# Sparse-attention logits as two products in the two row halves of the array, keys reloaded in four pieces

### What is the reference?

```python
q = rms_norm(q.reshape(B, T, DSA_HEADS, DSA_HD), g_q)      # 8 heads of 64
k = rms_norm(k.reshape(B, T, DSA_HEADS, DSA_HD), g_k)
_, sel = lax.top_k(score, 256)                             # the indexer's keys
logits = jnp.einsum('bqhd,bqkhd->bhqk', qb, kg) * (DSA_HD ** -0.5)
logits = logits - slopes[None, :, None, None] * dist[:, None]
p = jax.nn.softmax(logits, axis=-1)
out = jnp.einsum('bhqk,bqkhd->bqhd', p, vg)
...
def step(S, inp):                                          # DeltaNet, one chunk
    v_new = u_ - jnp.einsum('bhcd,bhde->bhce', w_, S)
    o = jnp.einsum('bhcd,bhde->bhce', qd, S) + jnp.einsum('bhij,bhje->bhie', qk_, v_new)
    S = S * l_[..., None, None] + jnp.einsum('bhcd,bhce->bhde', kd, v_new)
...
m = rms_norm(mem, g_mem[l])                                # memory rows
```

### Which lines change?

The two products of a head's logits are issued back to back, one on the array's rows 0 to 63 with keys 0 to 511, the other on rows 64 to 127 with keys 512 to 1023. For this the keys lie in SBUF with the first 512 keys of all heads in the upper 64 partitions and the others in the lower 64, and are loaded in four transfers of 512 KB, each behind one weight unit, in place of one transfer of 2 MB. Each head's queries have to be in both halves, so 16 products with the identity take the place of 4 transposes, and ScalarE copies 8 tiles in place of 4. The queries' tile is now gB, so the row g_xattn is loaded to gB later, after the last head's lmax. The memory rows come back behind the first two memory units, no longer between two earlier weight units.

```diff
-    between[26] = [("logits_0", 0)]
-    between[27] = [("logits", 0)]
+    between[26] = [("logits", 0)]
...
         if h + 1 < SH:
-            add("logits_0", h + 1)
+            add("logits", h + 1)
         if not last:
             add("s", c)
         if c >= 14:
             add("out", c)
-        if h + 1 < SH:
-            add("logits", h + 1)
...
-        qD = at("qD", [P, 4, P], 194)
+        qD = gB[:, :].rearrange("p (h c) -> p h c", c=P)
-        kD2 = at("kD2", [P, 4, SEQ], 79)
+        kD2 = at("kD2", [P, SH, BANK], 79)
...
-                elif n == AT["g", 2]:
-                    sp.wait_ge(unit_done, AT["g", 11] + 1)
-                    sp.wait_ge(m_rows, 16)
-                    for t in range(2):
-                        sp.dma_start(M0[t], m_dram[:, t * D:(t + 1) * D].rearrange("p (a c) -> p a c", a=4)).then_inc(m_rows, 16)
+                elif n in (AT["mem", 0], AT["mem", 1]):
+                    t = UNITS[n][1]
+                    if t == 0:
+                        sp.wait_ge(unit_done, AT["g", 11] + 1)
+                        sp.wait_ge(m_rows, 16)
+                    sp.dma_start(M0[t], m_dram[:, t * D:(t + 1) * D].rearrange("p (a c) -> p a c", a=4)).then_inc(m_rows, 16)
...
-            sp.wait_ge(masked, 1)
-            sp.dma_start(gB[:, :], g_xattn[0:1, :].to_broadcast([P, D])).then_inc(g_in, 16)
-            sp.dma_start(negdist[:, :], g_ffn[0:1, :].to_broadcast([P, D])).then_inc(row_in, 16)
             sp.wait_ge(m_tr, 4)
             sp.wait_ge(d_out, 32)
             for n in range(N_MEMORY + RING, N_WO + RING):
                 load(n)
-                if n == N_MEMORY + 5:
-                    sp.dma_start(kD2[:, :, :].rearrange("p a t -> p (a t)"), kd_dram[:, :]).then_inc(d_in, 16)
+                if N_KEYS <= n < N_KEYS + 4:     # N_KEYS = N_WO - 2
+                    half, par = divmod(n - N_KEYS, 2)
+                    src = kd_dram[SD * par:SD * (par + 1), :].rearrange("p (a t) -> p a t", t=SEQ)
+                    dst = kD2[SD * half:SD * (half + 1), :, :].rearrange("p (a l) t -> p a l t", l=2)
+                    sp.dma_start(dst[:, :, par, :], src[:, :, half * BANK:(half + 1) * BANK]).then_inc(d_in, 16)
+            sp.wait_ge(masked, 1)
+            sp.dma_start(negdist[:, :], g_ffn[0:1, :].to_broadcast([P, D])).then_inc(row_in, 16)
+            sp.wait_ge(d_in, 64)
...
             sp.wait_ge(lw, SH)
             sp.dma_start(Xo[:, :], xw[OWN * P:SEQ, :]).then_inc(xo_in, 16)
+            sp.dma_start(gB[:, :], g_xattn[0:1, :].to_broadcast([P, D])).then_inc(g_in, 16)
...
             def dq_transposes():
-                for j in range(4):
-                    mm = pe.transpose(ps[:, 6, j * P:(j + 1) * P], dqS[:, j * P:(j + 1) * P], ident[:, :])
+                for h in range(SH):
+                    for r in (0, SD):
+                        mm = pe.matmul(ps[r:r + SD, 6 + h // 4, h % 4 * P:(h % 4 + 1) * P], dqS[:, h * SD:(h + 1) * SD], ident[:, :],
+                                       start=True, stop=True)
...
+            def logits(h):
...
+                for half in range(2):
+                    r = slice(SD * half, SD * (half + 1))
+                    mm = pe.matmul(ps[:, half, :], qD[r, h, :], kD2[r, h, :], start=True, stop=True)
+                mm.then_inc(lg, 1)
...
             def dq_tr_():
-                for a in range(4):
-                    ins = act.activation(qD[:, a, :], ps[:, 6, a * P:(a + 1) * P], ACT.Copy, scale=cols_t[:, 56 + a:57 + a])
+                for h in range(SH):
+                    ins = act.activation(qD[:, h, :], ps[:, 6 + h // 4, h % 4 * P:(h % 4 + 1) * P], ACT.Copy,
+                                         scale=cols_t[:, 56 + h:57 + h])
```

More of the change, by code:

```diff
@@ L59 @@
 N_WO = len(UNITS)
+N_KEYS = N_WO - 2
 WO_ORDER = [4, 5, 6, 7, 0, 1, 2, 3]
@@ L489, in build_layer @@
         xmax, xsum, xrec = (small(x, 8) for x in ("xmax", "xsum", "xrec"))
-        cols_t = small("cols_t", 60)
+        cols_t = small("cols_t", 64)
         stage = small("stage", P)
@@ L796, in _ @@
                 load(n)
-                if n == N_MEMORY + 5:
-                    sp.dma_start(kD2[:, :, :].rearrange("p a t -> p (a t)"), kd_dram[:, :]).then_inc(d_in, 16)
+                if N_KEYS <= n < N_KEYS + 4:
[6 more added lines that the diff above has]
+            sp.wait_ge(d_in, 64)
             sp.wait_ge(unit_done, AT["mem", 7] + 1)
-            sp.wait_ge(d_in, 16)
             sp.dma_start(vD2[:, :, :].rearrange("p t c -> p (t c)"), vd_dram[:, :]).then_inc(d_in, 16)
@@ L1289, in chunk_out @@
                 mm.then_inc(p0_out[0], 1)
-            def logits_0(h):
+            def logits(h):
                 if h:
@@ L1297, in logits_0 @@
                     pe.wait_ge(dq_tev, 1)
[L1298 to L1306, removed]
+                    pe.wait_ge(d_in, 64)
+                for half in range(2):
+                    r = slice(SD * half, SD * (half + 1))
+                    mm = pe.matmul(ps[:, half, :], qD[r, h, :], kD2[r, h, :], start=True, stop=True)
+                mm.then_inc(lg, 1)
             def probs(h):
@@ L1326, in values @@
                     pe.wait_ge(p1_read[0], P1_NO[2, "z5"])
-                    pe.wait_ge(d_in, 32)
+                    pe.wait_ge(d_in, 80)
                 for t in range(TT // 2 * part, TT // 2 * (part + 1)):
@@ L1510, in _ @@
                  "dq_tr": dq_transposes, "z_tr": z_transposes, "prep": prep, "ks": from_keys, "v": new_v, "s": to_state, "qs": from_state,
-                 "out": chunk_out, "logits_0": logits_0, "logits": logits, "probs": probs, "values": values, "dsa_sum": dsa_sum, "mem_tr": mem_tr,
+                 "out": chunk_out, "logits": logits, "probs": probs, "values": values, "dsa_sum": dsa_sum, "mem_tr": mem_tr,
                  "mem_half": mem_half, "unit_mem": unit_mem, "mem_k_tr": mem_k_tr, "unit_wo": unit_wo, "gdn_out": gdn_out, "residual": residual, "norm": norm, "unit_xq": unit_xq,
@@ L1603, in small_tr @@
                 for h in range(SH):
-                    r = slice(SD * (h % 2), SD * (h % 2 + 1))
-                    act.activation(cols_t[r, 56 + h // 2:57 + h // 2], ps[r, 6, 305:306], ACT.Copy,
-                                   scale=SD ** -0.5 * 2.0 ** (h + 1))
+                    act.activation(cols_t[:, 56 + h:57 + h], ps[:, 6, 305:306], ACT.Copy, scale=SD ** -0.5 * 2.0 ** (h + 1))
                 alink(act.activation(cols_t[:, 53:54], ps[:, 6, 307:308], ACT.Copy, scale=GD ** -0.5))
```

### What did one profiled run look like?

One profiled execution on the slowest core, in us unless ns is written; L12 is line 12 of the kernel. 1 busy time (PEld: TensorE's weight loads), 2 busy tenths in 40 slices (PEclk: granted clock), 3 DMA queues, 4 the chain that ended last, 5 costly groups with the idle time before them and its releaser, 6 DMA issues.

```text
span 581.1 us, 13456 instructions; the slowest of 8 cores (573.6 to 581.1 us)
## 1 busy us (share of the span) xinstructions
PE 552.2 (95%) x5742; PEld 453.0 (78%) x5742; DVE 388.0 (67%) x617; ACT 346.5 (60%) x543; POOL 57.9 (10%) x118
## 2 busy tenths in 40 slices
PE   8899999999999999999977989989999999999997
PEld 6798797689998888777777767756767778888885
DVE  4972727793234666977769635664556868999994
ACT  5862666567987778333464222233347859888782
POOL 3077000000002000710000001012110000000000
PEclk9999999999999999999989999998999999999999
DMA  7942411018438112221450832030082997999980
GB/s 230 312 136 78 143 37 37 1 37 254 146 109 254 36 38 74 73 74 38 104 191 3 248 118 76 18 131 1 2 289 74 295 359 267 305 340 337 310 322 36
DMA packets 22971, 86.19 MB, mean 148 GB/s; under 512 B 2764, under 2 KB 3839, under 8 KB 22272
## 3 DMA queue, kind: packets, MB, share of 16 engines
q1 hardware_dynamic: 22912, 85.34, 45.7%
HBM read 79.56 MB, written 5.77 MB: 147 GB/s over the span
## 4 chain that ended last, share of the span: by engine, by line
PE 79%; DVE 9%; ACT 5%; issue 4%; DMA 2%; SPq 0%; ACTq 0%; DVEq 0%
PE ps L923 20%; PE ps L925 19%; PE ps L924 19%; PE ps L1168 3%; PE ps L1306 3%; PE ps L1065 2%; PE ps L1271 2%; DMA X<-xw 2%; ACT WS L1518 2%; DVE xn L1870 1%; PE ps L1331 1%; PE ps L1107 1%; PE ps L1248 1%; PE ps L1262 1%; PE ps L1319 1%
## 5 line engine op out<-in xcount | busy, mean ns | idle before, releaser
L1847 DVE TENSOR_TENSOR WS<-WR,WS 128x1024 fp32r<-128x1024 f32 (+1 forms) x127 | 152.4, 1225 | 70.5 <-ACT WS L1518 66.3
L1518 ACT ACTIVATE WS<-WR 128x1024 fp32r<-128x1024 f32 (+1 forms) x127 | 132.2, 1054 | 61.3 <-PE ps L925 55.3
L923 PE MATMUL ps<-WS,HS 128*128 128x256 f32 (+1 forms) x288 | 86.5, 300 | 1.2 <-ACT relu L1617 0.7
L925 PE MATMUL ps<-WS,HS 128*128 128x256 f32 (+1 forms) x288 | 84.9, 295 | 0.0
L924 PE MATMUL ps<-WS,HS 128*128 128x256 f32 (+1 forms) x288 | 84.8, 295 | 0.0
L923 PE MATMUL ps<-HS,WS 128*128 128x512 f32 (+2 forms) x176 | 68.5, 389 | 2.5 <-issue 2.5
L925 PE MATMUL ps<-HS,WS 128*128 128x512 f32 (+2 forms) x176 | 65.6, 373 | 0.0
L924 PE MATMUL ps<-HS,WS 128*128 128x512 f32 (+2 forms) x176 | 65.6, 373 | 0.0
L923 PEld LDWEIGHTS ps<-WS,HS 128*128 128x128 f32 x288 | 55.0, 191 | 4.0 <-DVE WS L1847 1.2
L925 PEld LDWEIGHTS ps<-WS,HS 128*128 128x128 f32 x288 | 55.0, 191 | 1.4
L924 PEld LDWEIGHTS ps<-WS,HS 128*128 128x128 f32 x288 | 55.1, 191 | 1.2
(11 more groups left out here) (352 smaller groups left out, 1032.4 us busy)
## 6 DMA issues: line engine op xcount, KB each, us to landing
WR<-weights SPq DMA_DIRECT2D x126, 512.0 KB, 9.8
X<-xw SPq DMA_DIRECT2D x8, 512.0 KB, 11.2
kd_spill<-kD SPq DMA_DIRECT2D x1, 2048.0 KB, 12.2
vd_spill<-vD SPq DMA_DIRECT2D x1, 2048.0 KB, 9.9
kD<-kd_spill SPq DMA_DIRECT2D x1, 2048.0 KB, 16.3
vD<-vd_spill SPq DMA_DIRECT2D x1, 2048.0 KB, 8.4
M_in<-mem SPq DMA_DIRECT2D x2, 512.0 KB, 6.1
mem_spill<-M_in SPq DMA_DIRECT2D x1, 1024.0 KB, 9.5
```

What stands on the lines that cost most here:

```text
L923: pe.matmul(acc, lhs[1], rhs[0], start=start, stop=False, skip_group_check=True)
L925: return pe.matmul(acc, lhs[0], rhs[0], start=False, stop=stop, skip_group_check=True)
L1518: return act.activation(dst, src, ACT.Copy, **kw)
L1847: dve.tensor_tensor(s[:, 1, 0:cols], WR[raw_slot(n)][:, 0:cols], s[:, 0, 0:cols].bitcast(F32), ALU.subtract).then_inc(lo_made, 1)
```

### How fast was the old version?

| what | before |
|---|---|
| time, median of 3 | 582.1 us |
| the profiled execution's own time; span of its slowest core (core 1) | 582.77 us; 581.1 us |
| spans of the 8 cores | 573.6 to 581.1 us |
| TensorE busy | 552.2 us (95%) |
| VectorE, ScalarE, GpSimd busy | 388.0 (67%), 346.5 (60%), 57.9 us (10%) |
| chain that ended last | TensorE 79%, VectorE 9%, ScalarE 5%, issue 4%, DMA 2% |
| logits products (L1306): first start to last start | 384.6 to 427.1 us, 32 records, two for each product |
| reload of the keys: 2048 KB, issue to landing | 16.3 us |
| reload of the memory rows: 2 x 512 KB, issue to landing | 6.3 us |

### Faster or slower?

Slower: a run takes 0.8% more time than it did.

The changed kernel takes 588.1 us (median of six runs, 585.8 to 589.3), the kernel before 582.7 us beside it. The ratio is 1.008, with a 95% interval of 1.0057 to 1.0102: slower by 0.8%. (Where executions of an experiment were disturbed, they are left out of its times and its ratio, which leaves one experiment with two runs.)

The account below looks back on a forecast made before the run. TensorE was taken as the limit between 384 and 437 us. From 582.1 us, minus 2.5 for the logits, minus 2.5 for the reloads, plus 1.5 for added query work, gave 578.6 us, range 575.0 to 582.5.

Parts of the forecast that it names:

- The limit: Between 384 and 437 us TensorE is the limit; the chain also runs through VectorE's u and lmax and state S.
- The logits: Attention heads: paired products in two row halves take about 0.86 us; every second head gains about 0.7, 2 to 3 us over eight.
- The reloads: TensorE's 2.51 and 2.00 us stalls are instructions late behind reloads; spread 512 KB pieces give back 2.5 of 4.5 us.
- The added query work: ScalarE's eight copies add 1.4 us, 16 products about 1.5 us more TensorE than four transposes; some hides, 1.5 us lost.
- The other side: Stalls stay or move, recurrence eats the logits gain, query products delay the convolution's tail: 584.5 us; slower by over 0.5%, chance 0.08.

Follow-up runs that it names:

- the logits' half alone: The changed kernel with the keys reloaded in one 2 MB transfer and the memory rows, both at their old places: 582.6 us, ratio 0.9991 to the kernel before.

### Why was the prediction wrong?

The prediction was 578.6 us, 575.0 to 582.5; the changed kernel takes 588.1 us against 582.7 before, 0.8% slower. The main cause is the reload of the sparse keys. As four pieces with rows of 2 KB, spread behind weight units, it keeps the DMA engines full just where TensorE runs hundreds of tiny products and uses up its instructions fastest; the next block of its instructions, which comes over the same DMA engines, arrives late, and TensorE stands still for 3.0 to 5.1 us in every core, at the same record of its program. The packet with that block starts 3.5 to 5.9 us after TensorE has passed the border of the block before, and 1.3 to 2.6 us after it when the keys come in one transfer. With the keys put into the kernel before as such pieces, and nothing else changed, the time rises by 0.67% (0.4 to 0.95) and the memory stage (from the memory rows to the first logits product) from 68.4 to 72.4 us. With the changed kernel's reload made one transfer with rows of 16 KB again, the stage falls from 73.4 to 69.0 us.

- **The limit.** Forecast: TensorE is the limit between 384 and 437 us, in the heads. Right for the heads, but the change's largest effect lay ahead of them, at 330 to 345 us.
- **The logits.** Forecast: a pair of products in two row halves takes about one product's time, the gain comes in every second head, 2 to 3 us in all. The mechanism is right and the size was a little small: the pair takes 0.96 us, two heads take 10.3 us instead of 11.2, and the part from the first logits to the end is 3.3 us shorter (39.6 + 154.0 against 35.8 + 154.5 us).
- **The reloads.** Forecast: TensorE's stalls of 2.5 and 2.0 us are instructions that come late behind bulk transfers, and pieces of 512 KB behind weight units give back 2.5 us. The reading of the stalls held: 36 of 36 stalls of 1 us or more for which the profile shows no releaser, in both kernels, end 1.2 to 1.6 us after a packet of 16 KB of the instruction queue has landed. The step that failed is the next one, that smaller transfers spread behind weight units hold the instructions back less. The term was put at -2.5 us and measured +5.0 us in the memory stage, 4.0 of it with the pieces alone. Neither stall gave anything back: the one behind the memory rows is 2.05 to 3.62 us in all eight cores, where it was 1.40 to 2.95 us in six, and the one behind the keys grew from at most 2.00 us to 2.98 to 5.06 us.
- **Why the pieces held back more.** The forecast counted the bytes in one transfer, not the time that the engines need for them nor what runs beside them. The pieces' rows are 2 KB instead of 16 KB, as the diff shows, and the same 2 MB take 8.8 to 9.9 us of all engines instead of 5.3 to 7.2. With rows of 4 KB in the same places the stage loses 2.4 us instead of 4.0, so the short rows are a part of the cause. The place is another: in one core (core 3) the DMA engines are busy for only 0.42 and 0.40 of the time in the two halves of the stretch from 334 to 342 us with the one transfer, and for 1.01 and 0.73 with the pieces. With the 2 KB pieces issued together at the old place the stage takes 72.1 us instead of 73.4 and the kernel 584.5 us, so the smaller part of the stage's loss hangs on spreading them, 1.3 us. No run with pieces is faster than the same kernel with one transfer.
- **Where the instructions run out.** The prediction took a stall as a cost of the transfer alone. It needs both, a late block and a stretch that uses instructions fast. Moved to the end of the stage, the same pieces left under 1 us of the stall near 341 us in seven cores, the stall near 364 us became 2.3 to 5.8 us, and the kernel took 588.0 us.
- **The added query work.** Forecast: 1.5 us lost. TensorE's 32 records take 2.64 us instead of 0.60 (2.0 more, where an estimate of 1.5 was given without a row for it), and ScalarE's eight copies about 2.1 us instead of 1.1, but the mark of the first memory transpose moves by 0.1 to 0.2 us only: nearly all of it hid. With all of the query work but both reloads as before, the kernel takes 582.6 us against 583.6 us (ratio 0.9991, 0.9961 to 1.0021).
- **The clock.** Not in the sum: in the changed kernel (core 3) the granted clock is 0.50 of full speed, the 1.2 GHz level, from 338 to 342 us, in and behind the long stall, and 0.66 in the next 4 us, with one product at 0.80 us where 0.50 us is usual, so a stall costs more than its own length.
- **The other side.** The strongest way to slower was named, stalls that stay or move, but priced at 584.5 us and left outside the range; it assumed that they could only keep their size.

Left open: what brings the changed kernel's second stall, near 366 us. It is there with either form of the reload (1.2 to 2.9 us with one transfer), and not in the kernel before, nor in that kernel with the keys in pieces. Two parts of the change can bring it, which no run separates: the 28 added product records, which shift TensorE's program against its blocks, and the row g_ffn, whose load moved from about 294 us to 357 us, a few us ahead of this stall. The trace speaks for the row, as here too the packet of instructions starts late: 2.5 to 4.0 us after TensorE crossed the last border ahead of this stall, at record 4018, where the kernel before has 0.6 to 1.3. Open too is why the granted clock falls in the heads of some cores between 388 and 410 us: the slowest core of every kernel is one of them, which is part of why the average core gains 1.9 us from the logits' half alone and the slowest only 1.0. The 0.5 us by which the part behind the last logits record grows is open as well (its mark moved ahead of a state product, so some of it is only the mark).

### What carries over to other kernels?

A stall with releaser "issue" in the middle of a run of many small TensorE products is a sign of late instructions; look in the DMA part for the instruction queue and for what fills the engines in the 10 us ahead of it. Splitting a reload into pieces did not help here with rows of 2 KB or of 4 KB; what gave the new order of the keys without the loss was to reorder them when they are spilled (four stores of 512 KB, which left the time up to the memory rows at 315.5 us against 315.3), so that the reload is one long row for each partition. When the metric is the slowest of eight cores, read the stages of all of them: a core's clock in one stage can hide or fake a difference of some us. Products on 64 rows are worth pairing across the two row halves: here the second one cost 0.1 us instead of 0.86.

### What did the runs show of the hardware that was not expected?

- A 2 KB row of a reload from DRAM takes a DMA engine 162 ns at the median (about three in ten take 84 ns), a 4 KB row 159 ns, a 16 KB row 611 to 814 ns: at the median a row of 2 KB was no faster than one of 4 KB. 2 MB take 8.8 to 9.9 us of 16 engines as rows of 2 KB and 5.3 to 7.2 us as rows of 16 KB.
- TensorE's instructions come in 45 packets of 16 KB over the whole kernel, an inference from the counts. The same two packets start 8.6 to 10.9 us apart in the changed kernel, where the DMA engines are full (share 0.89 and 1.01 from 330 to 338 us in core 3), and 3.6 to 6.3 us apart with one reload of the keys (share 0.42 and 0.40 from 334 to 342 us), and TensorE stops once it has run out. It shows one block of reserve: the packet that starts after the border at record 3382 holds what TensorE needs at the next border, record 3509.
- In all eight kernels and all cores, the 150 stalls of 1 us or more between 288 and 392 us with releaser "issue" end 1.1 to 1.8 us after such a packet has landed.
- They stand after only eight different product records of TensorE (2626, 2753, 3256, 3382, 3509, 3637, 4145, 4272), about 127 or a multiple of it apart. The long stall falls at the same record in all eight cores, although their transfers run apart by some us.
- In eight of eight profiled executions the slowest core is one whose granted clock was below full (0.77 to 0.92) between 388 and 410 us; 47 of the 64 cores had 1.00 there.
